# A weight stream through a hybrid trunk: three more homes for early units, and u and gate tiles in front of the pool tiles

### What is the reference?

```python
z = h @ w_in
a = a1 * sigmoid(a2); a = causal_dwconv(a, conv_a_w) + conv_a_b; a = silu(layernorm(a, ...))   # branch a
q, k, v = silu(causal_dwconv([dq, dk, dv], dn_conv_w))                                         # branch o:
o = gated_delta_rule(q, k, v, g, beta); o = rmsnorm(o, dn_norm_g) * silu(dgate)                 # a scan over chunks
u, vg = gelu(gm_in); c = u * (ws @ layernorm(vg) + bias)                                       # branch c
p = multiscale_pool(pool_in) @ pool_w * pool_scale                                             # branch p
gates = sigmoid(gate_in)                                    # four per-channel gates of 1024 features
merged = sum(gates[n] * (branch[n] @ w_branch[n]) for n in (a, o, c, p)); x = x + merged @ w_out
x = x + softmax(q(x) @ k(mem)) @ v(mem) @ wo                # 4 heads
x = x + square(relu(norm(x) @ w1)) @ w2                     # FFN of 4096
```

### What does the change do?

The stream's order is new: u_dgate and gate_p now lie in front of pool_vg and q. Units 8 to 11 are u_dgate, 12 to 15 gate_p, 16 to 19 pool_vg, 20 and 21 q; all others keep their numbers. TensorE's program follows: after the Gram products come u_dgate, gate_p, the value transposes, pool_vg in two batches, q, and the first level's products now stand between q's two halves. Three homes are lent from the start: slice 2 of `buf` to unit 4, slice 4 to unit 8, slice 3 to unit 13. They share semaphores with later tenants of the same slices (`AGAIN`). For that the squares of x move to slices 0 and 1, GpSimd clears `solved` after unit 8 is consumed and `y_m` after unit 13, and VectorE's `k_dec` waits for unit 4.

The load of the columns moves from SyncE's queue to ScalarE's; the right half of unit 0 goes behind the second slice of x, and x's last slice is cut in two. VectorE makes the first high part of the weights. TensorE runs eight matmuls on `ones` before the first product, and takes the first tiles in pieces of 4, 2 and 2 slabs. ScalarE's activations are reordered with the products, and VectorE masks the second level ahead of the first half of the query convolution.

```diff
-SLABS = [("kv", 8), ("conv", 8), ("pool_vg", 8), ("q", 4), ("u_dgate", 8), ("gate_p", 8), ("gate_c", 8),
+SLABS = [("kv", 8), ("conv", 8), ("u_dgate", 8), ("gate_p", 8), ("pool_vg", 8), ("q", 4), ("gate_c", 8),
...
-LENT = [(RING - 1 + end("kv"), RING - 1 + end("kv")),
-        (RING + end("kv"), end("gate_o") - 1),
-        (RING + 1 + end("pool_vg"), end("xk", 4) - 1),
+LENT = [(4, 4), (8, 8), (13, 13),
+        (RING + 3 + end("kv"), end("gate_o") - 1),
+        (RING + 2 + end("gate_p"), end("xk", 4) - 1),
...
+AGAIN = {RING + 7: RING, RING + 6: RING + 1, RING + 9: RING + 2}
...
-X_PARTS = [(0, 2), (2, 4), (4, 6), (6, 8)]
+X_PARTS = [(0, 2), (2, 4), (4, 6), (6, 7), (7, 8)]
...
-GATE_BANK = (0, 1, 0, 0)
+GATE_BANK = (1, 1, 0, 0)
...
-        x_sq = buf[:, 2:4, :].rearrange("p a (k t) -> p (a k) t", t=T)
+        x_sq = buf[:, 0:2, :].rearrange("p a (k t) -> p (a k) t", t=T)
...
         def _(sp):
-            sp.dma_start(cols[:, :], cols_d).then_inc(s["cols_in"], 16)
             for n, (first, after) in enumerate(X_PARTS):
                 sp.dma_start(xin[:, first:after, :], x_t[:, first:after, :]).then_inc(slice_in[n], 16)
                 if n == 0:
                     sp.dma_start(ring[:, 0, 0:D], wall[0][:, 0:D]).then_inc(part_in, 16)
+                elif n == 1:
                     sp.dma_start(ring[:, 0, D:2 * D], wall[0][:, D:2 * D]).then_inc(raw_in[0], 16)
-            lent_free = [(s["sq_sum"], 1), (unit_done, end("kv")), (s["v_t"], HEADS), (s["lv_t"], 2 * HEADS),
+            lent_free = [None, None, None, (unit_done, end("kv")), (s["v_t"], HEADS), (s["lv_t"], 2 * HEADS),
...
-            for part in range(0, KT, 2):
+            pe.wait_ge(s["ones_ready"], 1)
+            for n in range(8):
+                t.matmul(ps[:, 7, :], ones[:, :], ones[:, 0:1].to_broadcast([P, HALF]), start=True, stop=True)
+            for ks in (range(0, 4), range(4, 6), range(6, KT)):
...
             pe.wait_ge(s["kv_taken"], 8)
-            pool_vg(range(0, 2))
+            u_dgate(range(0, 4))
+            pe.wait_ge(s["a_tok"], 1)
             with_history(0, a_tok).then_inc(s["branch_tr"], 1)
-            pool_vg(range(2, 5))
-            pool_vg(range(5, KT))
+            u_dgate(range(4, KT))
+            gate_p(list(range(0, KT)))
             value_tokens()
+            pe.wait_ge(s["u_gelu"], 1)
+            pe.wait_ge(s["dg_silu"], 1)
+            pool_vg(range(0, 4))
+            pool_vg(range(4, KT))
             q_own()
+            level_products(0, 32)
             q_history()
             pool_sums()
-            u_dgate(range(0, KT))
-            gate_p([0, 1, 2])
+            level_corrections(0, 32)
+            gate_c([0, 1])
             pool_weights()
-            gate_p([3, 4])
-            level_products(0, 32)
-            gate_p([5, 6, 7])
-            q_features()
-            level_corrections(0, 32)
-            gate_c([0, 1, 2])
+            gate_c([2])
             quarters_back()
             mix()
...
         def _(pool):
+            pool.wait_ge(unit_done, 9)
             g.memset(flat, 0.0).then_inc(s["pool_made"], 1)
...
-            pool.wait_ge(unit_done, RING + end("kv"))
+            pool.wait_ge(unit_done, 14)
             g.memset(buf[:, 3, :], 0.0).then_inc(s["pool_made"], 1)
...
         def _(act):
+            act.dma_start(cols[:, :], cols_d).then_inc(s["cols_in"], 16)
...
+            act.wait_ge(unit_done, end("u_dgate"))
+            a.activation(u_gelu[0:64, :], ps[0:64, 2, :], ACT.Gelu).then_inc(s["u_gelu"], 1)
+            a.activation(silu_gate[64:128, :], ps[64:128, 2, :], ACT.Silu).then_inc(s["dg_silu"], 1)
             act.wait_ge(s["mem_in"], 16)
...
+            act.wait_ge(s["a_diag"], HEADS + 1)
+            gate_sigmoid(0)
...
         def _(dve):
+            dve.wait_ge(part_in, 16)
+            v.tensor_copy(w_hi[:, 0, :], ring[:, 0, 0:D]).then_inc(s["w_hi0"], 1)
...
+            dve.wait_ge(unit_done, 5)
...
+            level_masks(1, 64)
             q_conv((0, 1))
-            level_masks(1, 64)
+            level_done(1, 64)
             q_conv((2, 3))
-            level_done(1, 64)
```

### What does the profiler show before the change?

One profiled execution on the slowest core, in us unless ns is written; L12 is line 12 of the kernel. 1 busy time (PEld: TensorE's weight loads), 2 busy tenths in 40 slices (PEclk: granted clock), 3 DMA queues, 4 the chain that ended last, 5 costly groups with the idle time before them and its releaser, 6 DMA issues.

```text
span 330.9 us, 4615 instructions; the slowest of 8 cores (328.0 to 330.9 us)
## 1 busy us (share of the span) xinstructions
PE 295.8 (89%) x1857; PEld 155.1 (47%) x1857; DVE 143.8 (43%) x344; ACT 114.3 (35%) x241; POOL 47.7 (14%) x71
## 2 busy tenths in 40 slices
PE   0699999999999998999998999999999999677674
PEld 0488888846465444646462422384633333221111
DVE  0667989986988648666461310122101110000001
ACT  1784247078864473404015432232202211000001
POOL 0000000000001889898100000000000000000000
PEclk9999999999999999999999999999999999997999
DMA  7997999689999999999999999999999999999991
GB/s 155 311 309 283 327 343 337 255 235 316 328 352 315 335 332 340 340 344 337 340 343 344 317 301 359 333 337 345 345 335 339 339 339 343 333 332 344 308 328 42
DMA packets 16293, 104.49 MB, mean 316 GB/s; under 512 B 1936, under 2 KB 2448, under 8 KB 4624
## 3 DMA queue, kind: packets, MB, share of 16 engines
q1 hardware_dynamic: 15120, 101.51, 91.9%
q10 hardware_dynamic: 1152, 2.69, 2.5%
HBM read 103.93 MB, written 0.26 MB: 315 GB/s over the span
## 4 chain that ended last, share of the span: by engine, by line
PE 69%; DMA 20%; DVE 5%; ACT 3%; issue 1%; SPq 1%; DVEq 0%; ACTq 0%
PE ps L362 24%; DMA ring<-wall 12%; DMA buf<-wall 7%; PE ps L398 5%; PE ps L401 5%; PE ps L406 4%; PE ps L476 4%; PE ps L355 4%; PE ps L484 2%; PE ps L521 2%; PE ps L830 2%; PE ps L852 2%; PE ps L804 2%; PE ps L837 2%; PE ps L707 1%
## 5 line engine op out<-in xcount | busy, mean ns | idle before, releaser
L398 PE MATMUL ps<-x_hi,w_hi 128*128 128x512 f32 x64 | 26.8, 418 | 11.0 <-ACT w_hi L940 11.0
L362 PE MATMUL ps<-ring,h_last 128*64 128x512 f32 x120 | 29.4, 600 | 0.0
L362 PE MATMUL ps<-ring,buf 128*64 128x512 f32 x88 | 22.1, 624 | 7.0 <-DMA ring<-wall 6.3
L362 PE MATMUL ps<-ring,lhs 128*64 128x512 f32 x120 | 27.0, 595 | 0.4 <-DVE lhs L1564 0.4
L401 PE MATMUL ps<-x_lo,w_hi 128*128 128x512 f32 x64 | 26.1, 408 | 0.0
L932 POOL TENSOR_TENSOR a_conv<-tap_tmp,a_conv 128x256 f32<-128x256 f32 x30 | 22.7, 758 | 2.4
L930 POOL TENSOR_TENSOR tap_tmp<-a_feat,cols 128x256 f32<-128x256 f32 x31 | 20.7, 667 | 3.3 <-DVEq L1366 0.9
L1614 DVE TENSOR_TENSOR lhs<-ps,rows 128x512 f32<-128x512 f32 x1 | 0.7, 693 | 46.6 <-ACT rstd L1187 46.6
L398 PEld LDWEIGHTS ps<-x_hi,w_hi 128*128 128x128 f32 x64 | 12.8, 200 | 14.4 <-ACT w_hi L940 11.6
L1256 DVE SCALAR_TENSOR_TENSOR buf<-buf,cols 128x509 f32<-128x509 f32 (+2 forms) x24 | 18.0, 750 | 0.8
L940 ACT ACTIVATE buf<-ps 128x512 f32<-128x512 f32 (+1 forms) x14 | 7.5, 534 | 27.6 <-PE ps L355 11.1
(11 more groups left out here) (287 smaller groups left out, 489.0 us busy)
## 6 DMA issues: line engine op xcount, KB each, us to landing
ring<-wall SPq DMA_DIRECT2D x64, 1024.0 KB, 23.2
buf<-wall SPq DMA_DIRECT2D x18, 1024.0 KB, 25.6
late_ring<-wall SPq DMA_DIRECT2D x6, 1024.0 KB, 31.4
buf<-x_t SPq DMA_DIRECT2D x4, 512.0 KB, 11.1
ring<-wall SPq DMA_DIRECT2D x4, 512.0 KB, 20.0
mem_buf<-wall SPq DMA_DIRECT2D x2, 1024.0 KB, 9.1
buf<-wall SPq DMA_DIRECT2D x4, 512.0 KB, 26.7
mem_buf<-mem_d ACTq DMA_DIRECT2D x1, 1024.0 KB, 13.9
```

The lines of the kernel that those rows point to most:

```text
L362: ins = t.matmul(ps[e * 64:e * 64 + 64, bank, :], left, w[:, e * HALF:(e + 1) * HALF], start=first, stop=last)
L398: t.matmul(ps[:, n % HEADS, :], w, x_hi[:, k, :], start=k == 0, stop=False)
```

### How fast was the old version?

| | |
|---|---|
| median of 3 runs | 333.29 us |
| the profiled execution | 332.79 us |
| its span on the slowest core (core 5) | 330.9 us |
| spans of the eight cores | 328.0 to 330.9 us |
| TensorE busy | 295.8 us (89%) |
| VectorE, ScalarE, GpSimd busy | 143.8, 114.3, 47.7 us |
| moved by DMA | 104.49 MB, mean 316 GB/s |

### What was predicted before the run?

The weight stream, not TensorE, was taken to bound the kernel. Stall -4.4 and first load -0.4 make -4.8, from 333.29 to 328.5 us; everything else was booked at 0. Range 326.9 to 331.0, about 0.83.

### Did it help?

New time over old: 0.985, so faster.

The changed kernel takes 328.3 us (327.45 to 329.57, four runs) against 333.31 (333.23 to 333.81) for the kernel before on the same chip: a ratio of 0.985, with a 95% interval of 0.981 to 0.989. The forecast was 328.5.

What follows compares the result with a forecast made beforehand.

Steps and rivals of the forecast that it cites:

- The stall, -4.4: Weight stream at 60 to 72 us: three homes lent at once cover its standstill, gaining 4.4 us, bounds 3.9 and 4.9.
- a neighbour's share was prepaid: Stall term: part of a core's idle time was already used by its idle neighbour; hence 4.4, between 3.9 and 4.9.
- the stall moves: Rival, chance 0.13: unit 28's release, 3 to 4 us later, empties the queue near 110 us; 2 us lost, 330.5.
- The first load, -0.4: Kernel start: columns' load moved to ScalarE's queue, x leaves at 0.74 instead of 1.18; gain 0.4 us, bounds 0 and 0.5.
- Warm-up and the product's end: Key/value product ends 1 us earlier, bounds 1.5 earlier and 2.4 later; nothing booked on the kernel's end.
- u and gate units in front: About 84 to 119 us: reordered units release places, queue stays filled with 1.7 us to spare; booked 0, bounds 0 and 2 lost.
- more: Rival, chance 0.14: stall gives 4.9 and earlier releases fill slice 10's shortfall of 0.6; 327.4 us.
- The added waits: Pool and q units behind ScalarE's activations, GpSimd's clearing after unit 8: all hidden, activations ready near 94, asked for at 99.5.
- Masks, corrections and mix: VectorE and TensorE, 116 to 146 us: shift TensorE by a microsecond or two, cost 0 as more than one unit is queued.
- a hole between 100 and 140 us: Sign that the forecast is wrong: a hole of over 2 us in the stream there.
- the main case: The forecast's own case, chance 0.62: 328.5 us, its own range 327.7 to 329.6.
- slower: Rival, chance 0.06: new waits hold TensorE before the pool units; a slip of 9 us gives 335.8 us.

Runs made afterwards that it cites:

- the one with one home: Changed kernel with units 4 and 8 back in the ring, only unit 13's early home kept: 331.6 us, ratio 0.997 to the kernel before.
- the shifted stream: Changed kernel with 5 long and 35 tiny warm-up matmuls instead of 8 long, 64 more records: 327.5 us (cores 4 to 7), later 329.3, ratio 0.990.
- the third group: Repeats on another chip: changed kernel 333.1 us, ratio 0.9985 to the kernel before (333.1); also 64 more warm-up records, two gate slabs ahead of corrections, and both.
- gates between: Changed kernel with two slabs of gate c put ahead of the first level's corrections: 327.28 us, ratio 0.985 to the kernel before.

### Why was the prediction right, point by point?

**What bounds it.** Right: the end is that of the stream, the last weights are still queued for 26 to 30 us, and the last unit landed at 321.59 on the slowest core where 320.3 was forecast.

**The stall, -4.4.** Right: 4.3 us of stream by 72 us. It is also what the eight cores had lost: in the mean they moved 214 GB/s from 60 to 72 us, (341 - 214) / 341 x 12 = 4.5 us. The forecast read two cores and took the middle of its bounds; whether a neighbour's share was prepaid, as it argued, no run tests. And the term was booked to the homes, and they don't earn it by themselves: alone they gain 4.7 us by 72 and lose it by 128. The rival "the stall moves" is what becomes of half of this change.

**The first load, -0.4.** The x slice leaves at 0.74, as forecast:

```profile
0.74 0.36 SPq L306 DMA_DIRECT2D buf<-x_t  x1
```

The gain doesn't last. In the mean of the cores the first packet of x starts at 1.79 us instead of 2.42, and 1 MB has come by 6.24 us instead of 7.18; but by 12 us the cores have 2.50 MB instead of 2.48, 0.1 us, and the trial that undoes the move shows no more. The term was an issue time, and the stream had lost the lead again by 12 us; what took it was not followed. Its lower bound, 0, was nearly right.

**Warm-up and the product's end, booked at nothing.** The end comes 0.3 us earlier in the mean of the cores (64.6 against 64.9), not 1; on core 5 it is 66.18 instead of 65.55, later. The booking was right: the spare 1.2 us took it.

**u and gate units in front, booked at nothing.** The times of TensorE on core 5 were met within half a microsecond: the gates' end 97.26 (forecast 97.5), the values' 99.16 (99.5), the end of the first pool batch 105.67 (106.1). Unit 28 landed in 8.6 to 11.2 us on the eight cores, so the queue wasn't empty. What was missed is the gain: the queue is full from 72 to 128 us, where before it showed 280 to 320 GB/s in many windows, and this brought 1.9 us. It comes with the order and doesn't need the homes' lead: from 72 to 128 us the changed kernel moves 18.74 MB per core, the one with one home 18.67, the kernel before 18.08. The rival "more" named this kind of gain with 0.5 to 1.1 us in all.

**The added waits.** Hidden. On core 5 the u and delta-gate activations are ready at 95.65 (forecast 94) and asked for at 99.16.

**Masks, corrections and mix, booked at nothing with "more than one unit queued there".** Wrong; this is the step that failed, and the sign that the text itself had given, a hole between 100 and 140 us, did open: on core 2 the window from 132 to 136 us alone lost (341 - 123) / 341 x 4 = 2.6 us. Unit 36 was issued at 134.42 on core 2 and landed in 5.5 us, faster than the lone one of the earlier trace rows, which the forecast took for an empty queue. On cores 3 and 5 it took 4.8 and 5.5 us, on the other five 8.4 to 10.9. Core 2's:

```profile
DMA to landing us min/median/max: 5.5/5.5/5.5
```

The cost is 1.4 us in the mean of the cores. It isn't the cost of the moved work: the same work in the same order without the stop, in the shifted stream, shows no hole. The term should have asked what stands in one row of small instructions now. The products of line 631, the q history of line 489, two small steps and the corrections of line 641 are now one run of 198 matmul records, from 115.3 to 122.8 us with the stop in it; in the order of the kernel before, long gate matmuls lay between them.

Two sums of the forecast are slightly off, and nothing hangs on them. By its own terms the range of the main case is 327.9 to 329.9, not 327.7 to 329.6. The rival "slower" begins at 4.8 + 0.7 + 1.7 = 7.2 us of slip in all, where the text has 7.3 us behind the first 1.7.

That 328.5 came out so closely is luck: three errors cancel, a gain of 0.4 of which 0.1 is there, a gain of 1.9 not booked, and a loss of 1.4 not booked. On the chip of the third group, where the hole is deeper (6.02 MB per core from 128 to 148 us, 6.28 in the comparison at the top), the same kernel is no faster than before, and the forecast would have been wrong.

### What carries over to other kernels?

A stall of a transfer queue that is covered at one place is worth only what the next place lets through: follow the lead of the stream, in MB at fixed times, to the end of the kernel before booking it. A run of very short matmuls (here 198 records in 5.7 us without the stop) can outrun the supply of its own instructions; put a few long ones between them, and look for a wait that the profile puts down to "issue" at the same record on every core. A forecast that meets the time may still hold large errors; check each term by itself.

### What did the runs show of the hardware that was not expected?

By all that these runs show, TensorE stands still when its next 16 KB of instructions aren't there; the profile itself names no releaser. In the twelve traces of kernels with the new order there are 75 stops over 0.2 us without one, and all are behind the 852nd or 853rd matmul record, whatever instruction lies there (the corrections, or the q history of line 491); they last up to 3.4 us and end 0.9 to 1.6 us after the end of a packet of the instruction queue. The packets themselves take 0.9 to 3.1 us among the weights; those at the stop of the changed kernel took 0.9 to 1.8, so it is rather their start that is late. It isn't shown whether the packet was asked for late or held up by the weights; no trial took the weights away. The Trainium skill (Runtime: NRT & Kernel Launch, Instruction fetch mechanics) says that instructions come in blocks of 16 KiB, 256 at a time, through a queue of the sequencer's own, and that this is mostly hidden. The size agrees with the 15 packets here; that it is hidden does not, in this row of small matmuls.

The granted clock fell to 0.50 on six of the eight cores of the changed kernel, between 1.2 us before and 1.8 us after the end of the stop, for 3.4 to 6.8 us on four of them, 10.2 on core 2 and 13.7 on core 5, and the four cores with the lowest clock between 120 and 136 us were the four slowest. The spans of cores 4, 2 and 5, and that window on the same cores:

```profile
core 4: 322.3 us, clock 0.997
core 2: 327.8 us, clock 0.970
core 5: 326.8 us, clock 0.979
```

```profile
120.00:136.00 16.00, 15.97 (x171) 9.46 (x171) 10.75 (x30) 3.40 (x9) 14.35 (x22) 1.00 1.00 343
120.00:136.00 16.00, 14.22 (x125) 8.70 (x120) 7.07 (x18) 3.72 (x9) 14.35 (x22) 0.68 0.85 302
120.00:136.00 16.00, 14.13 (x112) 8.09 (x110) 6.69 (x16) 4.10 (x10) 14.43 (x21) 0.57 0.89 310
```

Core 4 stood too, for 1.53 us, and kept its 2.4 GHz. The length of the stop doesn't decide: with one home a core that stood 1.53 us fell for 13.7 us, and one that stood 1.97 us didn't fall. Nor is the stop needed for a short fall: in the kernel before, without any such stop, five of the eight cores fell to 0.50 for 3.4 us between 123 and 133 us, behind their own small matmuls and short waits. In the traces, falls of more than 3.4 us there come only behind a stop, and one of 0.69 us was enough (core 7, gates between). In the four traces with the shifted stream no core was at 0.50 at all between 20 and 310 us, also where it stood 1.0 and 1.35 us. What decides between the cores stays open.
